# One kept sum ahead of the next pair's weight sums, and token differences on VectorE instead of GpSimd

## The chip, the core and the metric

The kernel runs on one core of one Trainium2 chip. The time is device microseconds of the core from start to end of one execution; lower is better. A core has TensorE (matmuls, with its weight loads), VectorE, ScalarE, GpSimd, and SyncE, which here issues the transfers from and to HBM. Each engine works through its own instructions in order, and waits on semaphores that the other engines raise. In the profile they are PE (PEld for weight loads), DVE, ACT, POOL and SP.

## What is computed

One inference step of a two-layer decoder trunk, for one prompt of 1024 tokens and 32 sample tokens (8 sequences of 4), 1056 tokens together, model width 1024. Layer 0 mixes by windowed attention and a recurrent state, layer 1 by a gated recurrence; each layer then runs an MLP with 4096 hidden features:

```python
h = rmsnorm(x, p['norm_mlp'][layer])
x = x + (jnp.square(jax.nn.relu(h @ p['mlp_up'][layer])) @ p['mlp_down'][layer]).astype(dt)
```

The change lies in the up product `h @ mlp_up` of both MLPs, and there in its first step only.

## The kernel before

The residual stream `x` stays in SBUF, feature-major: 8 tiles of 128 features by 1056 tokens. All matrix products are made in three matmuls from a high and a low part of each operand (high by high, high by low, low by high), so every operand is first split: its copy in the matmul type is the high part, and the difference to the full value the low part.

The 32 tiles of 128 hidden features are taken in 16 pairs. A pair is a 2 by 2 block product (two feature halves by two token halves), made as seven block products instead of eight, P1 to P7, with sums of blocks as operands. On the weight side the sums are S1 to S4 (`weight_sum`, L684 in the profile), made by VectorE anew for every pair; ScalarE makes the high parts of all seven weight operands (`weight_high`, L697) and GpSimd the low parts (`weight_low`, L705). On the token side the operands stay the same for all 16 pairs, so they are made once, in the first pair: the plain halves (high parts L856 and L872, low parts L1021, called `lo0` to `lo7`), T2 and T3 (L1007 and L1011, low parts L1016), T1 (token half 1 minus token half 0 of four feature tiles, L737), B22 (high L880, low L1062), and T4 (L1071 and L1077, high L951, low L1115). ScalarE scales T1 by the norm's gain as it makes its high part (L941), and VectorE makes its low part (L1068). The tokens' squares are summed on VectorE too (`add`, L1030, labels `acc`); TensorE sums them over the features (L819) and ScalarE forms the norm's factor (`rms`), which is applied only to the results.

TensorE takes the products of a pair in the order P1, P2, P6, P7, P5, P3, P4 (L770), each as two halves of the tokens, 12 matmuls of 264 columns each. Banks are shared: P1, P6, P5 and P3 add up in one pair of banks, one behind the other, and ScalarE keeps copies of its contents on the way (`keep`, L902, labels `a`, `b`, `c`). P7 and P4 add up in another. VectorE then makes the four quadrants (`quadrant`): "11" from P2's bank and `a`, "22" from P7's and `c`, "12" from the shared bank alone, "21" from P4's and `b`. A quadrant is one addition (`q`, L1091), where there is a kept part, and one clamp and scaling (`r`, L1096), and ScalarE squares it (`square_out`, L912). All four go through one buffer `ff_r`, so each waits for the square of the one before.

What the change touches waits as follows. P4 waits for `q22`, since it goes on in the bank that `q22` reads, and for its operands. P1 of the next pair waits for `r12`, the last reader of the shared bank. P2 waits for `lo7`, P6 for `lo_T2_3`, P5 for `lo_T1_3` and for the low part of weight 5, P3 for `c`. ScalarE's copy of `c`'s second half stands behind its wait for T4's first half. GpSimd's differences wait for the last product of the layer before.

The order on every engine is written out by hand. On VectorE, in the first pair: T2 and T3 of the last feature tile in two halves, between the residual adds of the product before (L3813, in the second MLP with a scaling L3810 ahead); `lo7`; the low parts of T2 and T3; the last squares' sum; S4; the low parts of B22; those of T1; T4; quadrant "11"; the low parts of T4; S1, S2, S3 of the second pair; quadrants "22" and "12"; S4 of the second pair; quadrant "21". ScalarE makes the high parts of the second pair's weights 6, 7 and 5 between the squares of "11" and "22". SP loads a weight tile pair ahead, once the low parts and sums made from the buffer's old contents are there.

Of the kernel before, what the change touches and what calls it, by code (L numbers as in the profile page):

```python
# [10 lines left out]
ALU = mybir.AluOpType  # L11
# [5 lines left out]
KC = D // P  # L17
# [4 lines left out]
NT = 3  # L22
# [48 lines left out]
class Plan:  # L71
# [27 lines left out]
    def at(self, label, i=None, lag=0):  # L99

        return self.sem(label), self.value(label, i, lag)
# [42 lines left out]
class Kernel:  # L144
# [80 lines left out]
    def split_weight(self, pool, n, slot, slots=None):  # L225

        plan = self.plan
        raw = self.w_raw[:, :]
        hi, lo = (w.rearrange("p k c -> p (k c)") for w in (slots or self.slots)[slot])
        pool.wait_ge(self.sem("w_loaded"), (n + 1) * 16)  # L230
        s = plan.steps["pool"]
        pool.tensor_tensor(hi, raw, self.zeros, ALU.add).then_inc(s.sem, s.step())  # L232
        pool.wait_ge(s.sem, n * 2 + self.pool_first + 1)
        pool.tensor_tensor(lo, raw, hi.bitcast(F32), ALU.subtract).then_inc(s.sem, s.step())  # L234
# [255 lines left out]
class MLP:  # L490
# [208 lines left out]
    def weight_low(self, pool, w, p):  # L699

        K, n, at = self.K, self.n, self.K.plan.at
        s = K.plan.steps["split"]
        hi, lo = (flat(t) for t in self.block[p])
        pool.wait_ge(*at(f"act.{n}.{w}.hi{p}"))
        pool.tensor_tensor(lo, self.weight(w, p), hi.bitcast(F32), ALU.subtract).then_inc(s.sem, s.step(f"split.{n}.{w}.lo{p}"))  # L705
# [24 lines left out]
    def pool(self, pool):  # L730
        K, n, at = self.K, self.n, self.K.plan.at
        s = K.plan.steps["split"]
        for p in (1, 2, 6, 7):
            self.weight_low(pool, 0, p)
        pool.wait_ge(*at(f"pe.{self.out.n}.out{KC - 1}.{NT - 1}"))
        for j in range(4):
            pool.tensor_tensor(self.full(5, j), self.tokens(j, 1), self.tokens(j, 0), ALU.subtract)\  # L737
                .then_inc(s.sem, s.step(f"split.{n}.T1_{j}"))
        for p in (5, 3, 4):
            self.weight_low(pool, 0, p)  # L740
        for w in range(1, self.PAIRS):
            for p in (1, 2, 6, 7, 5, 3, 4):
                self.weight_low(pool, w, p)
        for g in range(self.GROUPS):
            for q in range(2):
                self.down_split(pool, g, q)
# [182 lines left out]
    def act(self, act):  # L929
        K, n, at = self.K, self.n, self.K.plan.at  # L930
        s = K.plan.steps["act"]

        def keep_both(w, m):
            for tp in range(2):
                self.keep(act, w, m, tp)

        self.act_rows(act)
        keep_both(0, 0)
        for j in range(4):
            act.wait_ge(*at(f"split.{n}.T1_{j}"))  # L940
            act.activation(self.high(5, j), self.full(5, j), ACT.Copy, scale=self.gain_of(j))\  # L941
                .then_inc(s.sem, s.step(f"act.{n}.hi_T1_{j}"))
        self.weight_high(act, 0, 5)
        self.weight_high(act, 0, 3)
        keep_both(0, 1)
        self.weight_high(act, 0, 4)
        self.act_root(act)
        for tp in range(2):
            self.keep(act, 0, 2, tp)
            act.wait_ge(*at(f"dve.{n}.T4_{tp}"))  # L950
            act.activation(self.far[:, :, 2, 0, tp], self.far_full[:, :, 2, 1, tp], ACT.Copy)\  # L951
                .then_inc(s.sem, s.step(f"act.{n}.hi_T4_{tp}"))
        for p in (1, 2):
            self.weight_high(act, 1, p)
        self.square_out(act, 0, "11")
        for p in (6, 7, 5):
            self.weight_high(act, 1, p)
        for where, p in (("22", None), ("12", 3), (None, 4), ("21", None)):
            if where:
                self.square_out(act, 0, where)  # L960
            if p:
                self.weight_high(act, 1, p)
        for w in range(1, self.PAIRS - 1):
            keep_both(w, 0)
            for p in (1, 2):
                self.weight_high(act, w + 1, p)
            self.square_out(act, w, "11")
            keep_both(w, 1)
            for p in (6, 7):
                self.weight_high(act, w + 1, p)  # L970
            keep_both(w, 2)
            self.weight_high(act, w + 1, 5)
            self.square_out(act, w, "22")
            self.square_out(act, w, "12")
            for p in (3, 4):
                self.weight_high(act, w + 1, p)
            self.square_out(act, w, "21")
        w = self.PAIRS - 1
        keep_both(w, 0)
        self.square_out(act, w, "11")  # L980
        keep_both(w, 1)
        keep_both(w, 2)
        self.square_out(act, w, "22")
        self.square_out(act, w, "12")
        for q in range(2):
            self.u_high(act, 0, q)
        self.square_out(act, w, "21")
        for g in range(1, self.GROUPS):
            for q in range(2):
                self.u_high(act, g, q)  # L990
        act.preload_act_table_set("natural_log_exp_and_others")
        for t in range(self.after.STEPS + self.after.LATE + 1):
            self.after.act_step(act, t)


    def dve_step(self, dve, k, c):

        K, n, at = self.K, self.n, self.K.plan.at
        s = K.plan.steps["dve"]
# [14 lines left out]
        def lower(p, j, name):  # L1014
            lo = self.low(p, j)
            dve.tensor_tensor(lo, self.full(p, j), self.high(p, j).bitcast(F32), ALU.subtract)\  # L1016
                .then_inc(s.sem, s.step(f"dve.{n}.lo_{name}_{j}"))
# [7 lines left out]
        def add(k):  # L1025
            dve.wait_ge(*at(f"act.{n}.sq{k}"))
            if k > 1:
                dve.wait_ge(*at(f"dve.{n}.acc{k - 1}"))
            src = self.sq_last if k == KC - 1 else self.sq
            dve.tensor_tensor(self.rstd[:, :], self.rstd[:, :], src[:, :], ALU.add).then_inc(s.sem, s.step(f"dve.{n}.acc{k}"))  # L1030
# [24 lines left out]
        for p, name in ((6, "T2"), (7, "T3")):  # L1055
            dve.wait_ge(*at(f"act.{n}.hi_{name}_3.1"))
            lower(p, 3, name)
        add(7)
        self.weight_sum(dve, 0, 4)
        for j in range(4):  # L1060
# [47 lines left out]
    def dve(self, dve):  # L1108
        K, n, at = self.K, self.n, self.K.plan.at
        s = K.plan.steps["dve"]  # L1110
        self.quadrant(dve, 0, "11")
        for tp in range(2):
            dve.wait_ge(*at(f"act.{n}.hi_T4_{tp}"))
            lo = self.far[:, :, 2, 1, tp]
            dve.tensor_tensor(lo, self.far_full[:, :, 2, 1, tp], self.far[:, :, 2, 0, tp].bitcast(F32), ALU.subtract)\  # L1115
                .then_inc(s.sem, s.step(f"dve.{n}.lo_T4_{tp}"))
        for w in range(self.PAIRS - 1):
            if w:
                self.quadrant(dve, w, "11")
            for m in (1, 2, 3):  # L1120
                self.weight_sum(dve, w + 1, m)
            self.quadrant(dve, w, "22")
            self.quadrant(dve, w, "12")
            self.weight_sum(dve, w + 1, 4)
            self.quadrant(dve, w, "21")
        w = self.PAIRS - 1
        for where in ("11", "22", "12"):
            self.quadrant(dve, w, where)
        for q in range(2):
            self.u_low(dve, 0, q)  # L1130
        self.quadrant(dve, w, "21")
        for g in range(self.GROUPS):
            for t in range(KC * NT):
                k, c = self.order(g, t)
                dve.wait_ge(*at(f"pe.{n}.d{g}.{k}.{c}"))
                if t == 0:
                    dve.wait_ge(K.plan.dve_done, K.plan.before(f"dve.{n}.d{g}.add0.0"))
                cols = slice(c * TC, (c + 1) * TC)
                dve.tensor_tensor(K.x[:, k, cols], K.x[:, k, cols], K.psum[:, t % self.RING, 0:TC], ALU.add)\  # L1139
                    .then_inc(s.sem, s.step(f"dve.{n}.d{g}.add{k}.{c}"))  # L1140
                if g == self.GROUPS - 1:
                    self.after.dve_step(dve, t)
                elif t in (7, 14):
                    self.u_low(dve, g + 1, t // 7 - 1)
        for t in range(KC * NT, KC * NT + self.after.LATE + 3):
            self.after.dve_step(dve, t)
# [3159 lines left out]
```

## Time and profile before

| | |
|---|---|
| runs, median (lowest to highest) | 3409.13 us (3400.35 to 3410.41), 3 runs |
| profiled execution, its time | 3413.17 us |
| profiled execution, its span | 3411.4 us |
| granted TensorE clock, mean | 0.977 |
| TensorE busy | 3261.3 us (96%) |
| VectorE busy | 1966.3 us (58%) |
| ScalarE busy | 1003.6 us (29%) |
| GpSimd busy | 1048.2 us (31%) |

The span runs from the first to the last instruction of the profiled execution; its time has a little more around it. Busy shares are means over the whole program, whose stages have different limits. A granted clock of 1.00 is TensorE at 2.4 GHz, 0.50 at 1.2 GHz.

### The profile page before, as it was taken

The page shows a single profiled execution, that of the slowest core. Times are in us where ns is not written, and L with a number is a line of the kernel's source. Part 1 is how long each engine was busy: PE and PEld are TensorE (multiplying, and loading weights), DVE is VectorE, ACT ScalarE, POOL GpSimd, SP SyncE. Part 2 cuts the span into 40 slices and gives each one's busy share as a digit, 9 for nine tenths or more (in the row PEclk, how much of TensorE's full clock was granted, in tenths as well). Part 3 has the DMA queues.
Part 4 walks back from the last instruction along what each step waited for, and adds up shares of the span by engine and source line. Part 5 has one row for each costly group of instructions (what it writes and reads, how often), then busy time and mean ns, then how long its engine had stood idle before and what let it go on. Part 6 is the DMA issues. An engine that isn't in the chain of part 4 may idle for free.

```text
span 3411.4 us, 71544 instructions
## 1 busy us (share of the span) xinstructions
PE 3261.3 (96%) x30948; PEld 3095.1 (91%) x30948; DVE 1966.3 (58%) x3052; ACT 1003.6 (29%) x1989; POOL 1048.2 (31%) x552
## 2 busy tenths in 40 slices
PE   7999889999998998999999989999999899999998
PEld 7998768888887888999999989999988899999998
DVE  5112864764665657444566684566556844456667
ACT  3344123342332334444100032221222444420002
POOL 3322110110113024444443333222212544444331
PEclk9999889998999999999999999999999999999999
DMA  5113630010011111233422201111122122343221
GB/s 167 58 57 107 189 120 13 23 35 15 23 35 53 60 48 63 101 103 114 143 95 81 100 32 50 66 62 58 58 88 87 57 101 101 108 151 101 82 95 70
DMA packets 100492, 270.56 MB, mean 79 GB/s; under 512 B 11272, under 2 KB 44724, under 8 KB 100056
## 3 DMA queue, kind: packets, MB, share of 16 engines
q1 hardware_dynamic: 55792, 190.60, 16.5%
q10 hardware_dynamic: 44392, 75.42, 6.4%
q8 instruction: 246, 4.03, 0.5%
q14 instruction: 62, 0.51, 0.0%
HBM read 201.17 MB, written 67.17 MB: 79 GB/s over the span
## 4 chain that ended last, share of the span: by engine, by line
PE 56%; DVE 3%; issue 1%; DMA 1%; ACT 0%; POOL 0%; ACTq 0%; DVEq 0%
PE psum L802 21%; PE psum L770 18%; PE psum L247 12%; PE psum L3423 2%; DMA act_lo<-c_lo 1%; DVE c_ks L3665 0%; PE psum L3468 0%; PE psum L3479 0%; PE psum L3461 0%; PE psum L3478 0%; PE psum L3406 0%; DVE nm_acc L325 0%; DVE x L1139 0%; DVE end_acc L325 0%; PE psum L3420 0%
## 5 line engine op out<-in xcount | busy, mean ns | idle before, releaser
L247 PE MATMUL psum<-act_hi,w_hi 128*128 128x352 f32 x2088 | 705.6, 338 | 26.0 <-DVE act_lo L342 10.7
L247 PE MATMUL psum<-act_hi,w_lo 128*128 128x352 f32 x2088 | 678.1, 325 | 0.0
L247 PE MATMUL psum<-act_lo,w_hi 128*128 128x352 f32 x2088 | 677.6, 325 | 0.0
L232 POOL TENSOR_TENSOR w_hi<-w_raw,derived 128x1024 fp32r<-128x1024 f32 x87 | 171.5, 1971 | 1438.7 <-PE psum L247 1324.1
L1139 DVE TENSOR_TENSOR x<-x,psum 128x352 f32<-128x352 f32 x768 | 391.6, 519 | 249.3 <-PE psum L802 249.0
L802 PE MATMUL psum<-ff_u_hi,w_hi 128*128 128x352 f32 x1536 | 498.1, 324 | 4.4 <-DVE ff_u_lo L1105 4.4
L802 PE MATMUL psum<-ff_u_lo,w_hi 128*128 128x352 f32 x1536 | 496.1, 323 | 0.0
L802 PE MATMUL psum<-ff_u_hi,w_lo 128*128 128x352 f32 x1536 | 495.9, 323 | 0.0
L247 PEld LDWEIGHTS psum<-act_hi,w_hi 128*128 128x128 f32 x2088 | 398.2, 191 | 54.0 <-issue 15.1
L247 PEld LDWEIGHTS psum<-act_lo,w_hi 128*128 128x128 f32 x2088 | 399.8, 191 | 2.2
L247 PEld LDWEIGHTS psum<-act_hi,w_lo 128*128 128x128 f32 x2088 | 398.7, 191 | 0.0
L770 PE MATMUL psum<-ff_near,ff_w_hi 128*128 128x264 f32 x2048 | 379.4, 286 | 6.8 <-issue 4.7
L770 PEld LDWEIGHTS psum<-ff_near,ff_w_hi 128*128 128x128 f32 x2048 | 320.6, 190 | 7.6 <-issue 4.8
L770 PE MATMUL psum<-ff_far,ff_w_hi 128*128 128x264 f32 x1536 | 286.5, 287 | 13.1 <-DVE ff_r L1091 12.2
L802 PEld LDWEIGHTS psum<-ff_u_hi,w_hi 128*128 128x128 f32 x1536 | 290.0, 189 | 5.3 <-issue 5.0
L770 PE MATMUL psum<-ff_near,ff_w_lo 128*128 128x264 f32 x1024 | 292.6, 286 | 0.0
L802 PEld LDWEIGHTS psum<-ff_u_lo,w_hi 128*128 128x128 f32 x1536 | 290.1, 189 | 0.6 <-issue 0.2
L802 PEld LDWEIGHTS psum<-ff_u_hi,w_lo 128*128 128x128 f32 x1536 | 290.4, 189 | 0.0
L770 PEld LDWEIGHTS psum<-ff_far,ff_w_hi 128*128 128x128 f32 x1536 | 240.7, 191 | 13.7 <-issue 12.6
L726 POOL TENSOR_TENSOR w_hi<-ff_raw,derived 128x1024 fp32r<-128x1024 f32 x64 | 123.2, 1925 | 419.1 <-PE psum L802 395.2
L926 ACT ACTIVATE ff_u_hi<-ff_u_raw 128x1056 fp32r<-128x1056 f32 x64 | 66.4, 1080 | 583.4 <-PE psum L802 553.5
L234 POOL TENSOR_TENSOR w_lo<-w_raw,w_hi 128x1024 fp32r<-128x1024 f32 x87 | 223.4, 2568 | 6.8
(508 smaller groups left out, 5690.1 us busy)
## 6 DMA issues: line engine op xcount, KB each, us to landing
ff_raw<-mlp SPq DMA_DIRECT2D x128, 512.0 KB, 4.2
w_raw<-weights SPq DMA_DIRECT2D x87, 512.0 KB, 3.7
u<-ff_stage SPq DMA_DIRECT2D x64, 528.0 KB, 3.0
ff_u_raw<-u SPq DMA_DIRECT2D x64, 528.0 KB, 4.7
s_cache<-cache_a ACTq DMA_DIRECT2D x32, 512.0 KB, 6.7
kv<-a_qkv ACTq DMA_DIRECT2D x12, 528.0 KB, 2.7
x<-x_in ACTq DMA_DIRECT2D x8, 528.0 KB, 5.2
y<-end_y SPq DMA_DIRECT2D x12, 352.0 KB, 2.4
```

The costliest lines, as they stand in the source:

```text
L232: pool.tensor_tensor(hi, raw, self.zeros, ALU.add).then_inc(s.sem, s.step())
L234: pool.tensor_tensor(lo, raw, hi.bitcast(F32), ALU.subtract).then_inc(s.sem, s.step())
L247: last = pe.matmul(out, w[:, k, :], h[:, k, cols], start=(start and k == ks[0] and m == 0), stop=(stop and k == ks[-1] and m == 2))
L726: pool.tensor_tensor(hi, raw, K.zeros, ALU.add).then_inc(s.sem, s.step(f"split.{n}.d{g}.hi{q}"))
L770: last = pe.matmul(out, weight[:, k], h[:, tp], start=(p in self.FRESH and k == 0 and t == 0), stop=(k == 3 and t == 2), skip_group_check= ...
L802: last = pe.matmul(out, w[:, k, :], u[:, cols], start=(q == 0 and m == 0), stop=(q == 1 and m == 2))
L926: act.activation(self.u_place(g, q)[0], self.u_raw[(2 * g + q) % 4][:, :], ACT.Copy)\
L1139: dve.tensor_tensor(K.x[:, k, cols], K.x[:, k, cols], K.psum[:, t % self.RING, 0:TC], ALU.add)\
L3423: last = pe.matmul(ps[64 * half:64 * half + 64, bank, 64 * b:64 * b + 64], k[:, t], q[:, t], start=True, stop=True)
```

## The change

Three things change, in the first pair of each MLP only. VectorE makes quadrant "22" of pair 0 ahead of S1, S2 and S3 of pair 1 instead of behind them. ScalarE squares it ahead of the high parts of pair 1's weights 6, 7 and 5. And the four differences T1 are formed by VectorE, between the low parts of T3 and the last squares' sum, and no longer by GpSimd between its splits of weights 7 and 5.

```diff
@@ MLP.pool
         for p in (1, 2, 6, 7):
             self.weight_low(pool, 0, p)
-        pool.wait_ge(*at(f"pe.{self.out.n}.out{KC - 1}.{NT - 1}"))
-        for j in range(4):
-            pool.tensor_tensor(self.full(5, j), self.tokens(j, 1), self.tokens(j, 0), ALU.subtract)\
-                .then_inc(s.sem, s.step(f"split.{n}.T1_{j}"))
         for p in (5, 3, 4):
@@ MLP.act
         for j in range(4):
-            act.wait_ge(*at(f"split.{n}.T1_{j}"))
+            act.wait_ge(*at(f"dve.{n}.T1_{j}"))
...
         self.square_out(act, 0, "11")
+        self.square_out(act, 0, "22")
         for p in (6, 7, 5):
             self.weight_high(act, 1, p)
-        for where, p in (("22", None), ("12", 3), (None, 4), ("21", None)):
-            if where:
-                self.square_out(act, 0, where)
-            if p:
-                self.weight_high(act, 1, p)
+        self.square_out(act, 0, "12")
+        for p in (3, 4):
+            self.weight_high(act, 1, p)
+        self.square_out(act, 0, "21")
@@ MLP.dve_step
             lower(p, 3, name)
+        for j in range(4):
+            dve.tensor_tensor(self.full(5, j), self.tokens(j, 1), self.tokens(j, 0), ALU.subtract)\
+                .then_inc(s.sem, s.step(f"dve.{n}.T1_{j}"))
         add(7)
@@ MLP.dve
         for w in range(self.PAIRS - 1):
             if w:
                 self.quadrant(dve, w, "11")
+            if w == 0:
+                self.quadrant(dve, w, "22")
             for m in (1, 2, 3):
                 self.weight_sum(dve, w + 1, m)
-            self.quadrant(dve, w, "22")
+            if w:
+                self.quadrant(dve, w, "22")
             self.quadrant(dve, w, "12")
```

## Rows read from the trace of the kernel before

**Rows 1.** TensorE's waits, whole run: us in total, times, longest.

```profile
PE psum L770 <- DVE ff_r L1091: 12.2, 2, 6.5
...
PE psum L770 <- issue: 4.7, 1, 4.7
...
PE psum L770 <- POOL ff_far_full L737: 2.1, 1, 2.1
```

**Rows 2.** Stretches, first MLP: length, PE/PEld/DVE/ACT/POOL busy, PEclk, DMA share, GB/s.

```profile
1324.20:1329.60 5.40, 5.40 (x25) 5.40 (x26) 3.34 (x3) 2.31 (x4) 4.11 (x4) 0.50 0.24 90
...
1329.60:1633.00 303.40, 303.40 (x2489) 303.40 (x2489) 137.13 (x160) 128.78 (x247) 151.18 (x104) 1.00 0.31 109
```

**Rows 3.** TensorE's timeline: start, us, engine, line, tiles, count [idle before <- releaser].

```profile
1324.17 0.78 PE L770 MATMUL psum<-ff_far,ff_w_hi 128*128 128x264 f32 x2 [6.50 <-DVE ff_r L1091]
...
1329.58 0.48 PE L770 MATMUL psum<-ff_near,ff_w_hi 128*128 128x264 f32 x2
...
2712.40 0.78 PE L770 MATMUL psum<-ff_far,ff_w_hi 128*128 128x264 f32 x2 [5.75 <-DVE ff_r L1091]
...
2716.81 0.41 PE L770 MATMUL psum<-ff_near,ff_w_hi 128*128 128x264 f32 x2
```

**Rows 4.** VectorE's timeline, first MLP.

```profile
1293.53 1.00 DVE L1007 SCALAR_TENSOR_TENSOR ff_near_full<-x,vec,ff_side 128x264 f32<-128x264 f32 x1
...
1300.03 1.25 DVE L1030 TENSOR_TENSOR ff_rstd<-ff_rstd,ff_sq_last 128x1056 f32<-128x1056 f32 x1
...
1304.52 5.88 DVE L1068 SCALAR_TENSOR_TENSOR ff_far<-ff_far_full,vec,ff_far 128x528 fp32r<-128x528 f32 x4
...
1313.15 2.43 DVE L1077 TENSOR_TENSOR ff_far_full<-ff_far_full,ff_near 128x1056 f32<-128x1056 f32 x2
...
1320.27 1.75 DVE L684 TENSOR_TENSOR ff_s<-ff_raw 128x512 f32<-128x512 f32 x1
...
1323.32 0.70 DVE L1091 TENSOR_TENSOR ff_r<-psum,ff_c 128x528 f32<-128x528 f32 x1
1324.06 1.33 DVE L1096 SCALAR_TENSOR_TENSOR ff_r<-ff_r,ff_rstd 128x528 f32<-128x528 f32 x1
```

**Rows 5.** VectorE's timeline, second MLP.

```profile
2680.78 1.56 DVE L1007 SCALAR_TENSOR_TENSOR ff_near_full<-x,vec,ff_side 128x264 f32<-128x264 f32 x1
...
2683.75 0.52 DVE L3810 TENSOR_TENSOR psum<-psum,out_rstd 128x352 f32<-128x352 f32 x1
...
2684.93 1.60 DVE L1007 SCALAR_TENSOR_TENSOR ff_near_full<-x,vec,ff_side 128x264 f32<-128x264 f32 x1
2686.56 0.49 DVE L1011 SCALAR_TENSOR_TENSOR ff_near_full<-x,vec,ff_near_full 128x264 f32<-128x264 f32 x1
...
2687.65 1.32 DVE L1016 TENSOR_TENSOR ff_near<-ff_near_full,ff_near 128x528 fp32r<-128x528 f32 x2
2688.89 1.25 DVE L1030 TENSOR_TENSOR ff_rstd<-ff_rstd,ff_sq_last 128x1056 f32<-128x1056 f32 x1
...
2693.37 2.80 DVE L1068 SCALAR_TENSOR_TENSOR ff_far<-ff_far_full,vec,ff_far 128x528 fp32r<-128x528 f32 x4
...
2698.93 4.51 DVE L1077 TENSOR_TENSOR ff_far_full<-ff_far_full,ff_near 128x1056 f32<-128x1056 f32 x2
...
2708.51 1.74 DVE L684 TENSOR_TENSOR ff_s<-ff_raw 128x512 f32<-128x512 f32 x1
...
2711.55 0.70 DVE L1091 TENSOR_TENSOR ff_r<-psum,ff_c 128x528 f32<-128x528 f32 x1
```

**Rows 6.** GpSimd's timeline, both MLPs.

```profile
1292.90 6.03 POOL L737 TENSOR_TENSOR ff_far_full<-x 128x528 f32<-128x528 f32 x4 [1.41 <-PE psum L247]
1303.92 1.82 POOL L705 TENSOR_TENSOR ff_w_lo<-ff_s,ff_w_hi 128x512 fp32r<-128x512 f32 x1 [5.00 <-ACT ff_w_hi L697]
...
2694.98 5.08 POOL L705 TENSOR_TENSOR ff_w_lo<-ff_s,ff_w_hi 128x512 fp32r<-128x512 f32 x1 [8.74 <-ACT ff_w_hi L697]
```

**Rows 7.** ScalarE's timeline, second MLP.

```profile
2691.76 2.62 ACT L941 ACTIVATE ff_far<-ff_far_full,vec 128x528 fp32r<-128x528 f32 x4
```

## The prediction

> **What bounds the kernel now.** I read the list of TensorE's waits first. Its up-phase lines (L770) are few: two waits for VectorE's kept sum `ff_r` (12.2 us together, the longest 6.5), one of 4.7 us whose releaser the profile does not name, and one of 2.1 us put down to GpSimd's differences [rows 1]. Then the table of stretches: in the 303 us behind the first pair of the first MLP TensorE is busy in all of them, at the full clock, and in the 5.4 us ahead of them it is busy too but at a granted clock of 0.50 [rows 2]. So this stage is bound by TensorE but for its first pair, and whatever starts the second pair's P1 earlier is kept to the end. The second MLP repeats the pattern once, so there are two places in the program.
>
> TensorE's own timeline gives the places [rows 3]. P4 of pair 0 starts at 1324.17 and 2712.40 after 6.50 and 5.75 us of idling; the next pair's P1 starts at 1329.58 and 2716.81. VectorE's timeline shows what P4 waits for: the kept sum `q22` (L1091 with `ff_c`) at 1323.32, ending 0.15 us before P4 starts [rows 4], and at 2711.55 [rows 5]. VectorE has no idle time marked on any of these rows: from the last residual add to `q22` it is a chain of back-to-back work, and its length sets P4. The other two long waits (2.1 and 4.7 us) are P2's, for `lo7` (L1021), in the same VectorE chain.
>
> **The reorder.** `q22` now goes ahead of the sums S1, S2 and S3 of the next pair. From S1's start to `q22`'s start is 1323.32 - 1320.27 = 3.05 us [rows 4] and 2711.55 - 2708.51 = 3.04 us [rows 5]. Does `q22` cost the same there? S1 took 1.75 us in that place, with GpSimd's next two splits still running; `q22`, which reads PSUM, took 0.70 [rows 4]. I take 0.70; the other end is 1.75, or 1.05 us less gain per MLP. The Trainium skill, "SBUF — State Buffer", section "Who interferes with whom", says that a VectorE instruction with two SBUF inputs contends with a GpSimd one that reads SBUF, and that one with at most one SBUF input does not. By that rule too the price is 0.70; without it the full bound of 1.75 would stay open, since no row here has `q22` start beside a split that already runs.
>
> **GpSimd's differences go.** Its four took 6.03 us from 1292.90 [rows 6], and VectorE's instructions beside them are slow. First MLP: from L1007 at 1293.53 to the last squares' sum (L1030) at 1300.03 is 6.50 us [rows 4]. Undisturbed, the same steps take 0.51 (L1007, priced by the equal-sized L1011's 0.49 with its gap) and 2688.89 - 2686.56 = 2.33 from L1011 on [rows 5]: 2.84. Freed: 3.66 us. Second MLP: 2680.78 to 2683.75 is 2.97 where 0.51 + 0.49 would do, and 2684.93 to 2686.56 is 1.63 where 0.51 would do [rows 5]: 1.97 + 1.12 = 3.09 us freed. ScalarE's half-tile copies inside this stretch could take over as the limit; the rows of the second MLP from 2686.56 on run undisturbed with those copies in them, so 2.33 already holds them.
>
> **VectorE's differences come.** Four 128x528 operations on two SBUF operands. Two of the same shape (L1016) start 2687.65 and the next instruction 2688.89: 0.62 each, so four cost 2.48 us [rows 5]. They stand between `lo_T3_3` and the last squares' sum, where GpSimd has nothing to do: its next split starts at 1303.92 after 5.00 us of idling, and at 2694.98 [rows 6]. If they were disturbed as L1007 was at 2684.93 (1.60 us for half the size), four would cost 6.4 or more; nothing runs there to do it, so I take 2.48 and keep part of the rest for the range.
>
> Net on VectorE: 3.66 - 2.48 = 1.18 us and 3.09 - 2.48 = 0.61 us earlier at L1030 and for everything behind it. So no consumer of the moved work is late: the row sum, S4, the B22 lows all start earlier than before. ScalarE's copies of the differences started at 2691.76 [rows 7]; the differences end near 2688.3 now, and ScalarE, freed of about 3 us of waiting itself, comes at about 2688.8. They are covered by some 0.5 us; if that cover went, a late copy would be late by that alone, and the low parts behind it start only 4 us later.
>
> **What collides next.** GpSimd's three splits (weights 5, 3, 4) met VectorE's L1068 in the first MLP (5.88 us for four) and L1077 in the second (4.51 for two), and in each the other row was undisturbed (2.80 and 2.43) [rows 4, 5]: 3.08 and 2.08 us. They come about 1.3 to 3 us earlier now, as do VectorE's operations. I leave the cost as it is; bounds are nothing, or 1.0 us more (the gap between the two MLPs). It can also hit GpSimd: one split took 5.08 us where another took 1.82 [rows 6].
>
> **P4 starts** 3.05 + 1.18 = 4.23 us earlier in the first MLP (1319.94) and 3.04 + 0.61 = 3.65 in the second (2708.75). TensorE can take that: it idled 6.50 and 5.75 there. P2's waits shrink too (`lo7` ends about 2.5 us earlier in the first MLP, where 2.1 were waited, and 3.1 in the second, where 4.7 become 1.6), but that is not added: P4 still waits for VectorE, so this time only moves P1 to P3 ahead of it.
>
> **The clock.** Undisturbed, a product (24 matmuls) takes 303.4 / 2489 x 24 = 2.92 us [rows 2]. P4 took 1329.58 - 1324.17 = 5.41 and 2716.81 - 2712.40 = 4.41 [rows 3]: the half clock cost 2.49 and 1.49. Idling of about 3.5 us is left ahead of P4 in the first MLP and 3 to 5 in the second, so I expect the clock to fall still, at the cheaper price of 1.49 in both: 1.00 gained in the first, nothing in the second. Bounds are 0 and 2.49 each.
>
> **Sum.** 4.23 + 1.00 + 3.65 = 8.9 us. The profiled execution, 3413.17 us with a span of 3411.4, becomes 3404.3. It lies 4.0 above the median of the runs, 3409.13; taken from that, 3400.2. The rest of the edit costs nothing: ScalarE's square of "22" now precedes its copies of the next pair's weights 6, 7 and 5, which P1 and P2 of that pair cover with 5.8 us. SP's transfers keep their order and conditions.
>
> **The rivals.**
> 1. *A new wait: `r12`.* P1 of pair 1 may not start before `r12` has emptied bank 0, and S1 to S3 now stand between `q22` and `r12`. In the first MLP: the low parts end at 1320.27 - 1.18 = 1319.09, then 0.74 for `q22` with its gap, 0.70 (as `q22`) to 1.33 (the row at 1324.06) for its second step, 2.00 (S1 at 0.70) to 3.05 for the sums, 0.70 for `r12`: 1323.2 to 1324.9 [rows 4]. P4 ends at 1324.4 if the clock falls, so mostly hidden. In the worst case P1 starts at 1324.9, a gain of 4.7; the second MLP by the same steps (2707.90 + 5.82 = 2713.7) gains 3.1. Sum 7.8: 3401.3. The best case caps the upside at 6.4 and 4.8.
> 2. *More than forecast*: the splits no longer meet VectorE (3.08 and 2.08 more), or the clock stays up. With all of it: 6.4 + 3.08 + 4.8 + 2.08 = 16.4 us, 3392.7. For it: the splits do reach VectorE at another point. Against: five splits still have to run beside a VectorE that never idles.
> 3. *The gain is spent*: splits or their copies cost VectorE 1.0 more per MLP, and the half clock costs 2.49 in both: 4.23 - 1.0 + 3.65 - 1.0 - 1.0 = 4.9 us, 3404.2; with dearer differences down to 1 us, 3408.
> 4. *Slower: the clock.* With shorter idling but more of it (ahead of P5, P3 and P4), the clock could fall and stay down through P4, P1 and P2 of the next pair, at 2.49 each: 7.5 us where 2.49 and 1.49 were paid. That takes 5.0 and 6.0, against 4.23 and 3.65: 3.1 us slower, 3412.2. It decides from a half-clock stretch of more than 13.4 us (twice 2.49 + 4.23). Against: the stretches here last 5.4 us or less [rows 2].
> 5. *Hidden anyway*: the second pair waits for something else, such as its weights, and nothing moves: 3409. Against: 303 us without a TensorE wait behind it.
>
> **How the numbers follow.** What a measurement of this kernel can tell from no change is about 0.3%, 10.2 us, so faster by that means below 3398.9. Forecast, saving 6 to 11 us (3398 to 3403): 0.50. Rival 1: 0.13. Rival 2 (11 to 16.4 us): 0.17. Rival 3 (1 to 6 us): 0.13. Rival 4: 0.04. Rival 5: 0.03. The range runs from rival 2's end to rival 3's, 3392.7 to 3408. Faster by over 0.3%: all of rival 2 and a third of the forecast, 0.34; slower by over 0.3%: 0.03, since rival 4's own price is below that bound; the rest, 0.63, within it.
>
> **What would show it.** The row `ff_r<-psum,ff_c` (L1091) starts ahead of the three L684 rows, 0.70 us long; TensorE's waits for it sum to 6 to 8 us, not 12.2; the 2.1 us wait is gone and the 4.7 is about 1.6. No GpSimd operation lies between the splits of weights 7 and 5. Eight new VectorE subtractions take about 0.7 us each; L1007, L1011 and L1021 ahead of them are back at 0.5, 0.5 and 0.76. P4 lasts 4.4 us or less; the pair after has no TensorE wait. I am wrong if L1068, L1077 or the differences lengthen, if P1 waits for `r12`, or if the half clock runs on.

## The result, and the profile after

The changed kernel takes 3392.65 us (median of 20 runs, 3388.80 to 3404.59); the kernel before, run beside it, takes 3404.11 us (median of 20 runs, 3397.81 to 3423.29). The ratio is 0.9962, with a 95% interval from 0.9951 to 0.9973: faster by 0.27 to 0.49%. The forecast was 3400.2 us with a range from 3392.7 to 3408.0, so the time lies 0.05 us under the range's low end.

The profiled execution takes 3389.58 us, its span is 3387.8, and the mean granted clock 0.984; before it was 3413.17, 3411.4 and 0.977. Lines have moved: L770 is now L766, L1091 is L1090, L1096 is L1095, L1030 is L1026, L1068 is L1067, L1077 is L1076, L1115 is L1114. The differences stood at L737 on GpSimd; now they are L1055 on VectorE.

TensorE's waits in the changed kernel (total us, times, longest), which answer to [rows 1]:

```profile
PE psum L766 <- DVE ff_r L1090: 6.2, 2, 3.1
...
PE psum L766 <- POOL ff_w_lo L705: 3.6, 2, 1.8
...
PE psum L766 <- issue: 1.5, 1, 1.5
```

The waits for the kept sum went from 12.2 to 6.2 us. The wait of 2.1 us is gone and the one of 4.7 is 1.5. One wait is new: 1.8 us in each MLP for GpSimd's low part of weight 5. TensorE's timeline, both MLPs, which answers to [rows 3] (P1 of pair 0 stands first in each MLP, P4 and the next P1 last):

```profile
1275.32 0.40 PE L766 MATMUL psum<-ff_near,ff_w_hi 128*128 128x264 f32 x2
...
1292.70 0.51 PE L766 MATMUL psum<-ff_far,ff_w_hi 128*128 128x264 f32 x2 [1.79 <-POOL ff_w_lo L705]
...
1301.93 0.53 PE L766 MATMUL psum<-ff_far,ff_w_hi 128*128 128x264 f32 x2 [3.12 <-DVE ff_r L1090]
...
1306.46 0.41 PE L766 MATMUL psum<-ff_near,ff_w_hi 128*128 128x264 f32 x2
...
2658.66 0.40 PE L766 MATMUL psum<-ff_near,ff_w_hi 128*128 128x264 f32 x2
...
2687.16 0.48 PE L766 MATMUL psum<-ff_far,ff_w_hi 128*128 128x264 f32 x2 [3.12 <-DVE ff_r L1090]
...
2691.69 0.41 PE L766 MATMUL psum<-ff_near,ff_w_hi 128*128 128x264 f32 x2
```

Absolute times can't be compared between two profiles, since the stages ahead vary by more than 20 us (shown further down). So the first pair is measured from its own P1. P4 starts 1301.93 - 1275.32 = 26.61 us behind P1 and the next pair 31.14 us behind it; before it was 31.51 and 36.92. In the second MLP it is 28.50 and 33.03, where 32.29 and 36.70 stood. The two pairs became 5.78 and 3.67 us shorter: 9.45 us, against 8.9 in the forecast.

Stretches of the changed kernel, first MLP, P4 and the 303.5 us behind it, which answer to [rows 2] (length; busy time of PE, PEld, DVE, ACT, POOL; granted clock; DMA share; GB/s):

```profile
1301.93:1306.46 4.53, 4.53 (x25) 4.53 (x26) 4.44 (x6) 2.83 (x5) 1.84 (x3) 0.62 0.00 0
1306.46:1610.00 303.54, 303.54 (x2492) 303.54 (x2491) 134.34 (x161) 129.85 (x249) 154.14 (x106) 1.00 0.32 110
```

P4 still loses part of the clock (0.62 granted, 0.50 before), and behind it TensorE is busy without a gap as before: what the first pair gains is kept. VectorE's timeline, first MLP, which answers to [rows 4]:

```profile
1276.19 0.49 DVE L1003 SCALAR_TENSOR_TENSOR ff_near_full<-x,vec,ff_side 128x264 f32<-128x264 f32 x1
...
1279.05 2.56 DVE L1055 TENSOR_TENSOR ff_far_full<-x 128x528 f32<-128x528 f32 x4
1281.52 1.25 DVE L1026 TENSOR_TENSOR ff_rstd<-ff_rstd,ff_sq_last 128x1056 f32<-128x1056 f32 x1
...
1283.29 2.80 DVE L1061 SCALAR_TENSOR_TENSOR ff_far<-x,vec,ff_far 128x528 fp32r<-128x528 f32 x4
1286.01 2.80 DVE L1067 SCALAR_TENSOR_TENSOR ff_far<-ff_far_full,vec,ff_far 128x528 fp32r<-128x528 f32 x4
1288.73 2.80 DVE L1070 SCALAR_TENSOR_TENSOR ff_far_full<-x,vec,ff_near 128x528 f32<-128x528 f32 x4
1291.56 4.47 DVE L1076 TENSOR_TENSOR ff_far_full<-ff_far_full,ff_near 128x1056 f32<-128x1056 f32 x2
...
1296.68 1.08 DVE L1095 SCALAR_TENSOR_TENSOR ff_r<-ff_r,ff_rstd 128x528 f32<-128x528 f32 x1
...
1301.09 0.69 DVE L1090 TENSOR_TENSOR ff_r<-psum,ff_c 128x528 f32<-128x528 f32 x1
1301.82 1.04 DVE L1095 SCALAR_TENSOR_TENSOR ff_r<-ff_r,ff_rstd 128x528 f32<-128x528 f32 x1
1302.78 0.68 DVE L684 TENSOR_TENSOR ff_s<-ff_raw 128x512 f32<-128x512 f32 x1
```

Four things are to be seen. L1003 takes 0.49 us where L1007 took 1.00: nothing disturbs it now. The four differences start at 1279.05 and the sum behind them at 1281.52: 2.47 us. The kept sum (1301.09) stands ahead of the weight sums (1302.78). And the low parts of T1 (L1067) take 2.80 us, not 5.88, while T4 (L1076) takes 4.47, not 2.43: the collision has moved. GpSimd's timeline, both MLPs, shows the other side of it and answers to [rows 6]:

```profile
1285.12 7.52 POOL L705 TENSOR_TENSOR ff_w_lo<-ff_s,ff_w_hi 128x512 fp32r<-128x512 f32 x1 [10.97 <-ACT ff_w_hi L697]
...
1297.91 4.39 POOL L705 TENSOR_TENSOR ff_w_lo<-ff_raw,ff_w_hi 128x512 fp32r<-128x512 f32 x2 [0.71 <-ACT ff_w_hi L697]
...
2670.36 7.53 POOL L705 TENSOR_TENSOR ff_w_lo<-ff_s,ff_w_hi 128x512 fp32r<-128x512 f32 x1 [12.15 <-ACT ff_w_hi L697]
```

The split of weight 5 took 1.82 us in the first MLP and 5.08 in the second [rows 6]; it takes 7.52 and 7.53 now.

### The profile page after: what moved, and what is told of

Read it like the earlier page. It is cut to its first block, busy times and chain, and to the rows that moved or that the text cites. A ratio compares the mean times of both kernels' runs of the same rounds, so it can differ in the third digit from the quotient of the medians.

```text
span 3387.8 us, 71544 instructions
## 1 busy us (share of the span) xinstructions
PE 3245.1 (96%) x30948; PEld 3079.2 (91%) x30948; DVE 1955.3 (58%) x3060; ACT 1002.8 (30%) x1989; POOL 1046.3 (31%) x544
## 4 chain that ended last, share of the span: by engine, by line
PE 77%; DVE 7%; issue 2%; ACT 1%; DMA 1%; POOL 0%; ACTq 0%; DVEq 0%
PE psum L798 21%; PE psum L247 19%; PE psum L766 18%; PE psum L2411 2%; PE psum L3425 2%; PE psum L2428 1%; PE psum L2199 1%; PE psum L2385 1%; PE psum L2465 1%; PE psum L2327 1%; PE psum L2398 1%; PE psum L2431 1%; DMA act_lo<-c_lo 1%; DVE c_ks L3667 1%; DVE s_sc L1865 0%
## 5 line engine op out<-in xcount | busy, mean ns | idle before, releaser
L766 PE MATMUL psum<-ff_near,ff_w_hi 128*128 128x264 f32 x2048 | 376.6, 285 | 2.8 <-issue 1.5
L766 PEld LDWEIGHTS psum<-ff_near,ff_w_hi 128*128 128x128 f32 x2048 | 317.9, 188 | 3.8 <-issue 3.4
L766 PE MATMUL psum<-ff_far,ff_w_hi 128*128 128x264 f32 x1536 | 285.8, 287 | 9.8 <-DVE ff_r L1090 6.2
L766 PE MATMUL psum<-ff_near,ff_w_lo 128*128 128x264 f32 x1024 | 291.1, 284 | 0.0
L766 PEld LDWEIGHTS psum<-ff_far,ff_w_hi 128*128 128x128 f32 x1536 | 240.2, 190 | 10.6 <-issue 6.6
```

The costliest lines, as they stand in the source:

```text
L766: last = pe.matmul(out, weight[:, k], h[:, tp], start=(p in self.FRESH and k == 0 and t == 0), stop=(k == 3 and t == 2), skip_group_check= ...
```

## The experiments

The theory is that the change is worth what its two first pairs show, 9.5 to 10 us, by four parts: the reorder (3.05 us in each MLP), the differences' move (1.18 and 0.61), a smaller collision, and a shorter P4 in the first MLP, whose clock falls less. The rival is that something more was gained ahead of the MLPs, since the runs differ by 11.5 us and the profiled spans by 23.6.

| kernel | P4 behind P1, first / second MLP | next pair behind P1 | ratio to before, 95% interval |
|---|---|---|---|
| before | 31.51 / 32.29 | 36.92 / 36.70 | |
| e1, e10: before, again | 31.52 / 32.29, 31.51 / 32.28 | 36.93 / 36.62, 36.92 / 37.41 | 0.9996 (0.9982 to 1.0009), 1.0005 (0.9992 to 1.0019) |
| changed | 26.61 / 28.50 | 31.14 / 33.03 | 0.9962 (0.9951 to 0.9973) |
| e2, e9: changed, again | 26.61 / 28.27, 26.59 / 27.92 | 31.12 / 32.74, 31.11 / 32.39 | 0.9964 (0.9947 to 0.9980), 0.9978 (0.9964 to 0.9992) |
| e3: reorder alone | 28.46 / 29.22 | 32.74 / 32.90 | 0.9979 (0.9964 to 0.9993) |
| e4: differences alone | 29.67 / 31.56 | 34.52 / 36.22 | 0.9993 (0.9979 to 1.0008) |
| e5: differences twice | 29.75 / 31.65 | 34.28 / 35.33 | a single run: 3402.07 us |
| e6: GpSimd's copy too | 30.94 / 31.88 | 36.35 / 36.40 | a single run: 3407.95 us |
| e7: a wait ahead of L1067 | 27.29 / 29.33 | 31.68 / 33.85 | a single run: 3402.38 us |
| e8: T4's low parts first | 26.00 / 27.48 | 30.52 / 30.87 | 0.9967 (0.9952 to 0.9982) |

**e1 and e2: both kernels again, not edited.**

> The kernel before, unchanged, run as if it were a new one. Theory A (the edit is worth what its two stages show, about 9.4 us, and what the medians show beyond that is scatter of single runs of the kernel before): ratio 1.000 within 0.003; in its profile the first pair takes 36.9 us in the first MLP and 36.7 in the second (from the first matmul of P1 to the first of the next pair's P1), while the stage ahead of the first MLP can differ by up to 17 us from the other profile of the same kernel. Rival B (the kernel before is reliably slow ahead of the MLPs, so the change also saves some 4 us there): its stage ahead of the first MLP repeats within 2 us the 1292.7 us of the earlier profile.

> The changed kernel again. Theory A: ratio 0.9972 (9.4 us of 3404), single runs scattered over 0.3%; first pairs of 31.1 and 33.0 us. Rival B: ratio 0.9962 again, and the stage ahead of the first MLP lies again near 1275 us where that of the kernel before lies near 1292.

Measured: e1 3403.39 us (12 runs) and e2 3393.09 (7 runs), beside 3404.75 (30 runs of the kernel before on that chip). The first pairs repeat to 0.03 us in the first MLP; the second MLP's scatters by some tenths. The stretch ahead of the first MLP doesn't repeat. Here it stands (and what lies behind it) for the first profile of the kernel before, then for e1:

```profile
0.00:1292.66 1292.66, 1206.39 (x15351) 1082.88 (x15352) 704.51 (x1112) 441.30 (x1002) 255.20 (x116) 0.96 0.20 66
1292.66:3411.40 2118.74, 2054.95 (x15599) 2012.25 (x15598) 1261.74 (x1941) 562.33 (x987) 793.03 (x436) 0.99 0.25 87
```

```profile
0.00:1284.09 1284.09, 1200.69 (x15350) 1077.20 (x15351) 704.22 (x1112) 440.57 (x1002) 256.09 (x116) 0.97 0.20 67
1284.09:3403.20 2119.11, 2056.20 (x15600) 2013.42 (x15598) 1260.38 (x1941) 562.38 (x987) 792.43 (x436) 0.99 0.25 87
```

And the same two stretches of the changed kernel, then of e2:

```profile
0.00:1275.32 1275.32, 1191.22 (x15351) 1068.60 (x15351) 703.61 (x1112) 440.81 (x1002) 256.14 (x116) 0.98 0.21 67
1275.32:3387.80 2112.48, 2053.92 (x15600) 2010.61 (x15598) 1251.68 (x1949) 562.02 (x987) 790.14 (x428) 0.99 0.26 88
```

```profile
0.00:1297.22 1297.22, 1214.33 (x15350) 1088.14 (x15351) 704.39 (x1112) 440.69 (x1002) 255.38 (x116) 0.96 0.20 66
1297.22:3407.70 2110.48, 2055.51 (x15600) 2012.14 (x15598) 1253.09 (x1949) 561.85 (x987) 788.98 (x428) 0.99 0.26 88
```

The first row of each is work that the change doesn't touch. The same changed kernel took 1275.32 us for it once and 1297.22 another time, with the same matmuls and the same busy time of the other engines, but at a granted clock of 0.98 and 0.96. So most of the 23.6 us between the two spans, 17.3 us, lies in this stretch and is scatter, no property of the change. Behind P1 the changed kernel needs 2112.5 and 2110.5 us, the kernel before 2118.7 and 2119.1. That is 7.4 us between the means, less than the pairs show, since the work behind them scatters too: the stretch behind the second MLP's up product took 387.1 us in three of these four profiles and 388.6 in the first one of the changed kernel, and the stretch between the two up products 1043.0 to 1044.8 over all profiles of both kernels.

**e3 and e4: each half alone.** In e3 GpSimd keeps the differences and only the order changes; in e4 the order stays and only the differences move. As edits of the changed kernel, without ScalarE's part of them:

```diff
# e3
+        pool.wait_ge(*at(f"pe.{self.out.n}.out{KC - 1}.{NT - 1}"))
+        for j in range(4):
+            pool.tensor_tensor(self.full(5, j), self.tokens(j, 1), self.tokens(j, 0), ALU.subtract)\
...
-        for j in range(4):
-            dve.tensor_tensor(self.full(5, j), self.tokens(j, 1), self.tokens(j, 0), ALU.subtract)\
...
# e4
...
-            if w == 0:
-                self.quadrant(dve, w, "22")
             for m in (1, 2, 3):
                 self.weight_sum(dve, w + 1, m)
-            if w:
-                self.quadrant(dve, w, "22")
+            self.quadrant(dve, w, "22")
```

> Only the reorder: the kept sum ahead of the three weight sums, its square moved on ScalarE; GpSimd still makes the differences. By my sum P4 starts 3.05 and 3.04 us earlier than before and its half clock costs 1.0 less in the first MLP: first pairs of 32.9 and 33.7 us, 7.1 us together, ratio 0.9979. P2 still waits 2.1 and 4.7 us. Rival (the two halves only work together, since TensorE waits for something else once one is gone): less than 4 us together, ratio above 0.9988.

> Only the differences: VectorE forms them, GpSimd does not, the kept sum stays behind the weight sums. By my sum P4 starts 1.18 and 0.61 us earlier: first pairs of about 35.7 and 36.1 us, ratio 0.9995; P2's waits shrink to nothing and 1.5 us. Rival (VectorE's 2.48 us more work outweighs what GpSimd's absence gives back, as VectorE's chain sets P4): P4 0.5 to 2.5 us later than before in both, ratio 1.0005 to 1.0015.

Measured: e3 3399.45 us and e4 3401.15 (12 runs each). The reorder alone starts P4 31.51 - 28.46 = 3.05 us earlier in the first MLP and 32.29 - 29.22 = 3.07 in the second, as forecast to 0.03 us, and shortens the two pairs by 4.18 + 3.80 = 8.0 us, not 7.1: in the second MLP P4 ran at the full clock behind 2.67 us of idling. The differences alone start P4 1.84 and 0.73 us earlier and shorten the pairs by 2.40 + 0.48 = 2.9, more than forecast in the first MLP, where the split of weight 5 takes 7.52 us as in the changed kernel. Together the halves give 10.9 us, a little more than both at once (9.5 to 10). Neither rival holds.

Most of the gain is the reorder. It stays clear of 1 in e3's interval; e4's, from 0.9979 to 1.0008, can't tell its 2.9 us (2.9 of 3405, a ratio of 0.9991) from nothing.

**e5: VectorE makes the differences twice. e6: GpSimd makes them too,** into a place that nobody reads; both keep the changed kernel otherwise.

```diff
# e5
+        for j in range(4):
+            dve.wait_ge(*at(f"dve.{n}.T1_first_{j}"))
+            dve.tensor_tensor(self.full(5, j), self.tokens(j, 1), self.tokens(j, 0), ALU.subtract)\
+                .then_inc(s.sem, s.step(f"dve.{n}.T1_{j}"))
# e6
+        pool.wait_ge(*at(f"pe.{self.out.n}.out{KC - 1}.{NT - 1}"))
+        for j in range(4):
...
+            pool.tensor_tensor(self.quarter(self.stage[:, 1], j % 2), self.tokens(j, 1), self.tokens(j, 0), ALU.subtract)\
+                .then_inc(s.sem, s.step(f"split.{n}.spare_{j}"))
```

> The changed kernel with VectorE's four differences made twice in a row (the second set overwrites the first with the same values). If VectorE's chain sets P4, P4 starts 2.48 us later than in the changed kernel, 29.1 and 31.0 us behind P1, each difference taking 0.70. Rival (VectorE has slack there, and P4's earlier start came from the reorder alone): P4 stays at 26.6 and 28.5.

> The changed kernel with GpSimd making the four differences as well, into a place that nobody reads, where it made them before. If GpSimd's operations beside it are what lengthened VectorE's instructions, L1007, L1017 and L1012 lengthen again, the last squares' sum starts 3.7 and 3.1 us later than in the changed kernel, and P4 too (30.3 and 31.6 us behind P1). Rival (ScalarE's copies or the end of the product before lengthened them): no change.

VectorE's timeline of e5, first MLP:

```profile
1287.46 2.56 DVE L1055 TENSOR_TENSOR ff_far_full<-x 128x528 f32<-128x528 f32 x4
1289.94 2.56 DVE L1059 TENSOR_TENSOR ff_far_full<-x 128x528 f32<-128x528 f32 x4
...
1294.18 5.88 DVE L1065 SCALAR_TENSOR_TENSOR ff_far<-x,vec,ff_far 128x528 fp32r<-128x528 f32 x4
```

The first four cost 1289.94 - 1287.46 = 2.48 us, the forecast's term to the hundredth. P4 came 3.14 and 3.15 us later than in the changed kernel, not 2.48, because the shift let the splits meet other instructions: L1065 is 5.88 us long here, where the changed kernel has 2.80, and T4 and the first result behind it are undisturbed again. That is 3.08 us lost where the changed kernel loses 2.41 (2.04 at T4, 0.37 at the first result), and 2.48 + 0.67 = 3.15.

VectorE's timeline of e6, first MLP, and in the second fence GpSimd's row beside it:

```profile
1287.31 0.99 DVE L1009 SCALAR_TENSOR_TENSOR ff_near_full<-x,vec,ff_side 128x264 f32<-128x264 f32 x1
...
1296.28 1.24 DVE L1032 TENSOR_TENSOR ff_rstd<-ff_rstd,ff_sq_last 128x1056 f32<-128x1056 f32 x1
```

```profile
1286.69 6.01 POOL L739 TENSOR_TENSOR ff_stage<-x 128x528 f32<-128x528 f32 x4 [1.41 <-PE psum L247]
```

Beside GpSimd's 6.01 us L1009 takes 0.99 us, as in the kernel before, where the changed kernel has 0.49. The squares' sum (L1032) starts 9.84 us behind P1 (11.48 in the second MLP), where the changed kernel has 6.20 and 8.11: GpSimd's four subtractions cost VectorE 3.64 and 3.37 us though nobody waits for them. Doing the same four itself costs it 2.48. That is the change's second half, shown by itself; the forecast had 3.66 and 3.09. P4 comes 4.33 us later in the first MLP, 0.7 more than the sum, as the splits meet other instructions there too, and 3.38 in the second.

**e7: one wait of VectorE on itself, ahead of T1's low parts.**

```diff
+        dve.wait_ge(*at(f"dve.{n}.lo_B22_3"))
         for j in range(4):
             dve.wait_ge(*at(f"act.{n}.hi_T1_{j}"))
```

> The changed kernel with one more wait on VectorE, between the B22 lows (L1061) and the T1 lows, on VectorE's own last result. If GpSimd's split of weight 5 takes 7.5 us because VectorE's instructions follow each other without a gap, it gets in at the wait now and takes under 2.5 us, P5's wait for it (1.8 us) goes or becomes one for VectorE, and the T1 lows lengthen from 2.80 to between 4.9 and 5.9 us as in the first MLP of the kernel before; P4 stays within 1 us of 26.6 and 28.5. Rival (it is held by something else): 7.5 us again, 2.80 again.

VectorE's timeline of e7, first MLP, and in the second fence GpSimd's:

```profile
1295.48 2.81 DVE L1061 SCALAR_TENSOR_TENSOR ff_far<-x,vec,ff_far 128x528 fp32r<-128x528 f32 x4
1298.32 5.76 DVE L1068 SCALAR_TENSOR_TENSOR ff_far<-ff_far_full,vec,ff_far 128x528 fp32r<-128x528 f32 x4
...
1306.83 2.43 DVE L1077 TENSOR_TENSOR ff_far_full<-ff_far_full,ff_near 128x1056 f32<-128x1056 f32 x2
```

```profile
1297.32 2.10 POOL L705 TENSOR_TENSOR ff_w_lo<-ff_s,ff_w_hi 128x512 fp32r<-128x512 f32 x1 [10.96 <-ACT ff_w_hi L697]
```

A gap of 0.03 us (1298.29 to 1298.32) was enough: the split takes 2.10 us, not 7.52, and the collision is back on T1's low parts, 5.76 where the changed kernel had 2.80, with T4 (L1077) back at 2.43. P5 waits 1.06 us, by the times now for T1's low parts (they end at 1304.08, P5 starts at 1304.18). P4 starts 0.68 and 0.83 us later than in the changed kernel; 27.29 us behind P1 in the first MLP is what the forecast had, 31.51 - 4.23 = 27.28. So the 0.67 us by which the first MLP beat the forecast come from where the splits get in.

**e8: T4's low parts ahead of the first result, the first pair's results in another order.**

```diff
-        self.quadrant(dve, 0, "11")
         for tp in range(2):
             dve.wait_ge(*at(f"act.{n}.hi_T4_{tp}"))
...
+        self.quadrant(dve, 0, "22")
+        self.weight_sum(dve, 1, 1)
+        self.quadrant(dve, 0, "12")
+        self.weight_sum(dve, 1, 2)
+        self.quadrant(dve, 0, "11")
```

> The changed kernel with VectorE's first pair in another order: the T4 lows ahead of quadrant 11, then quadrant 22, S1, quadrant 12, S2, quadrant 11, S3, S4, quadrant 21; ScalarE's squares follow, and the first store of the first pair waits for the square of 11. P4 needs the T4 lows and the kept sum of 22, but nothing of quadrant 11, so it starts the 1.7 us of that quadrant earlier or a little more (24.5 to 24.9 and 26.4 to 26.8 us behind P1); with less than 1.5 us of idling ahead of it the clock stays up and P4 takes 2.9 us. First pairs of about 27.6 and 29.3 us, 7 us less than the changed kernel, ratio about 0.9950. Rival (the wait only moves: the next pair's P1 waits for quadrant 12, whose buffer passes through the square of 22 first): less than 2 us better than the changed kernel, ratio 0.996 to 0.997.

Measured: 3399.05 us (11 runs; 3410.51 for the kernel before, 16 runs). P4 starts 0.61 and 1.02 us earlier than in the changed kernel, not 1.7, and the two pairs are only 0.62 + 2.16 = 2.8 us shorter, not 7. VectorE's timeline of e8, first and second MLP:

```profile
1315.37 4.60 DVE L1114 TENSOR_TENSOR ff_far<-ff_far_full,ff_far 128x1056 fp32r<-128x1056 f32 x2
1319.89 0.69 DVE L1091 TENSOR_TENSOR ff_r<-psum,ff_c 128x528 f32<-128x528 f32 x1
...
2700.38 1.70 DVE L1114 TENSOR_TENSOR ff_far<-ff_far_full,ff_far 128x1056 fp32r<-128x1056 f32 x1 [0.56 <-ACT ff_far L947]
2702.66 1.26 DVE L1114 TENSOR_TENSOR ff_far<-ff_far_full,ff_far 128x1056 fp32r<-128x1056 f32 x1 [0.59 <-ACT ff_far L947]
```

Moved ahead, the low parts meet the splits (4.60 us, 3.48 in the changed kernel), and in the second MLP they wait for ScalarE's copies (0.56 and 0.59). The stretch from P4 to the next P1 in e8, both MLPs:

```profile
1320.74:1325.26 4.52, 4.52 (x25) 4.52 (x25) 4.13 (x6) 1.87 (x3) 1.12 (x2) 0.62 0.00 0
...
2704.69:2708.08 3.39, 3.15 (x24) 2.96 (x25) 3.39 (x4) 0.76 (x2) 2.08 (x2) 1.00 0.00 0
```

In the first MLP, behind an idling of 2.51 us, the clock still fell (0.62). In the second it stayed up in P4, but it had fallen in P5 already (4.55 us at 0.62, behind 1.78 us of idling), so the short idling of 0.56 us isn't shown to be the reason. Nor does the second MLP keep what its first pair gained. TensorE's timeline shows two waits in the next pair that the changed kernel doesn't have:

```profile
2715.44 0.48 PE L766 MATMUL psum<-ff_near,ff_w_hi 128*128 128x264 f32 x2 [1.27 <-ACT ff_a L898]
2725.35 0.48 PE L766 MATMUL psum<-ff_far,ff_w_hi 128*128 128x264 f32 x2 [0.90 <-ACT ff_c L898]
```

From its P1 to its last matmul the up product takes 338.1 and 341.0 us in e8, 338.6 and 340.5 in the changed kernel: the wait has moved on. By its interval e8 can't be told from the changed kernel.

**e9 and e10: both kernels a third time, on one chip.**

> The changed kernel a third time, for the 3 us by which its medians lie lower than its two first pairs explain (12.4 us against 9.6 us). Theory A (scatter ahead of the MLPs, where nothing is changed): ratio about 0.9972, and the first matmul of the first MLP anywhere between 1275 and 1297 us. Rival B (the changed program is also faster ahead of the MLPs): ratio about 0.9963 and that matmul near 1279 us.

> The kernel before a third time, as the control beside it: ratio 1.000 within 0.0015; its first pairs 36.9 and 36.7 us; its first matmul of the first MLP between 1275 and 1297 us under theory A, near 1284 or later under rival B.

Measured: e9 3397.81 us and e10 3408.57 (12 runs each), beside 3407.13 (23 runs). The three ratios of the changed kernel are 0.9962, 0.9964 and 0.9978; those of the kernel before to itself 0.9996 and 1.0005. The means of three profiles give pairs of 36.92 and 36.91 us before, 31.12 and 32.72 after: 5.80 + 4.19 = 10.0 us, a ratio of 0.9971, which lies in all three intervals. The first MLP's P1 came at 1281.35 in e9 and 1283.05 in e10, and at 1275.32 to 1297.22 in the three profiles of the changed kernel, as theory A had it; behind P1 the means of three are 2120.2 us before and 2111.0 after, 9.2 us apart. The lowest runs beside each other, 3397.81 and 3388.80, differ by 9.0. So the theory stands. A small extra gain ahead of the MLPs can't be excluded at this scatter, but nothing measured asks for one.

## Why the prediction came out as it did

**The base failed.** The step was "It lies 4.0 above the median of the runs, 3409.13; taken from that, 3400.2". That median was of three runs. The same kernel has a median of 3404.11 in the 20 runs beside the changed one, 3404.75 in 30 on another chip, 3407.13 and 3410.51 in 23 and 16 on others, and its single runs go from 3397.30 to 3423.29. Beside the changed kernel the base was 5.0 us lower than the step had it. From 3404.11 the same sum gives 3404.11 - 8.9 = 3395.2, and the same bounds give 3387.7 to 3403.0, which holds the 3392.65. The range held bounds for each term of the change and none for the base, which was the least certain number in it; the three runs' own spread, 3400.35 to 3410.41, was there to be read.

Between the medians lie 11.5 us, 2.6 more than the sum. The first pairs account for 0.6 of that in the first profile and 1.1 in the means of three; the rest lies within the interval, and its cause is not shown. The forecast gave 0.63 to a difference within 0.3% and 0.34 to a gain beyond it; the median gain is 0.38%, with 0.27 to 0.49 as its interval.

**The reorder** held: 3.05 and 3.07 us in e3, forecast 3.05 and 3.04. The kept sum's price beside a split that already runs was the open point, 0.70 or 1.75. It took 0.69 (from 1301.09), while GpSimd's two splits ran from 1297.91 for 4.39 us. By the Trainium skill, "SBUF — State Buffer", section "Who interferes with whom", a VectorE instruction with at most one SBUF input, outside its 2-port modes, doesn't contend with GpSimd: the rows agree, since the next one, L1095 with two, took 1.04, and 0.71 undisturbed (L1096 at the first result in the kernel before). The trace before could have closed the point: there the second MLP's `q11`, of the same form, starts beside a split that already runs. VectorE's row, then GpSimd's:

```profile
2703.36 0.70 DVE L1091 TENSOR_TENSOR ff_r<-psum,ff_a 128x528 f32<-128x528 f32 x1
```

```profile
2702.27 2.33 POOL L705 TENSOR_TENSOR ff_w_lo<-ff_raw,ff_w_hi 128x512 fp32r<-128x512 f32 x1
```

**The differences** held: the squares' sum starts 6.20 us behind P1 where it was 7.37, 1.17 us earlier (forecast 1.18), and 8.11 in the second MLP where it was 8.78 [rows 5], 0.67 (0.61). ScalarE's copies did not become late: what is behind them on VectorE, L1067, runs undisturbed at 2.80 us.

**The collision was mis-sized.** "I leave the cost as it is" meant 3.08 us in the first MLP. It moved to T4 and cost 4.47 - 2.43 = 2.04 there and 1.08 - 0.71 = 0.37 at the first result: 2.41, so 0.67 less, and P4 starts 4.90 us earlier, not 4.23. The price is the new wait of P5 for weight 5's low part (1.8 us), which lies ahead of P4's wait and costs nothing. In the second MLP P4 starts 3.79 us earlier (4.02 and 4.37 in e2 and e9), forecast 3.65. That L1077 lengthens was one of the forecast's signs of being wrong, and in the first MLP it did, 2.43 to 4.47; but L1068 shortened by more.

**The clock** came as argued in the first MLP and, in one profile of three, in the second. In that profile TensorE idles 3.12 us ahead of P4 in both, P4 runs partly at the lower clock, and it takes 4.53 us (forecast 4.41): 0.88 gained in the first MLP, 0.12 lost in the second. So 4.90 + 0.88 + 3.79 - 0.12 = 9.45. In the second MLP of e2 and e9 the clock fell in P5 instead, behind 1.78 us of idling, and P4, behind 1.01 and 0.99, ran at the full clock. In the changed kernel's first profile P5 kept the full clock behind the same 1.78. Nor does the length of the idling ahead of P4 alone decide it, as the forecast took it: in e5's second MLP P4 idled 3.45 us and kept the clock. Its stretch from P4 to the next P1:

```profile
2701.70:2705.38 3.68, 3.15 (x25) 2.97 (x25) 3.59 (x6) 1.98 (x4) 0.98 (x2) 1.00 0.00 0
```

What decides where the clock falls stays open.

**The rivals.** Rival 1's wait exists, where the clock stays up in P4. That is the second MLP of e2 and e9. TensorE's timeline of e2, VectorE's kept sum in the second fence, and in the third the stretch of P5 and that from P4 to the next P1:

```profile
2708.60 0.48 PE L766 MATMUL psum<-ff_far,ff_w_hi 128*128 128x264 f32 x2 [1.01 <-POOL ff_w_lo L705]
...
2713.07 0.48 PE L766 MATMUL psum<-ff_near,ff_w_hi 128*128 128x264 f32 x2 [1.29 <-DVE ff_r L1095]
```

```profile
2707.74 0.71 DVE L1090 TENSOR_TENSOR ff_r<-psum,ff_c 128x528 f32<-128x528 f32 x1 [0.37 <-ACT ff_stage L908]
```

```profile
2699.96:2704.51 4.55, 4.55 (x24) 4.55 (x25) 4.51 (x4) 1.36 (x2) 4.47 (x2) 0.62 0.00 0
...
2708.60:2713.07 4.47, 3.18 (x25) 3.00 (x25) 4.38 (x6) 1.98 (x4) 1.77 (x2) 1.00 0.00 0
```

The profile puts P4's wait down to GpSimd, but `q22` ended at 2708.45, 0.15 us before P4 starts, as in the kernel before, so it was again the kept sum. The next P1 then waits 1.29 us for `r12` (1.30 in e9), and from P4 to it 4.47 us pass, about as many as with the fallen clock. So the full clock in P4 gains nothing there. Rival 2 is what the time looks like, 11.5 us between the medians, but its mechanism gave only 0.67 of its 7.5 us; the pairs' 9.5 to 10 lie in the forecast's own band of 6 to 11. Rivals 3 to 5 did not show: no half-clock stretch runs on, and the pair after has no wait.

## What to carry to other kernels

Take the base of a forecast from as many runs as there are and put its scatter into the range: a change of 9 us is smaller than the 25 us between the extreme runs of one kernel, and two traces of such a change are compared from a common instruction onward, not by their spans. An operation that GpSimd makes "for free" beside a busy VectorE has a price on VectorE; measure it, since here it was higher than the operation itself. When a result is waited for, first ask which work ahead of it in its engine's order nobody waits for yet.

## What the runs showed of the hardware

A GpSimd instruction with two SBUF inputs can be held for long by VectorE: the split of weight 5 took 7.52 us while VectorE ran 2.80 + 2.80 us of instructions of 0.7 us back to back (L1067, L1070) and the rest of L1061, and ended 1.1 us behind the gap of 0.03 us with which L1076 follows L1070 (1291.53 to 1291.56). From there on both were slow: L1076 took 4.47 us, not 2.43, and the next two splits 2.30 and 2.32. The Trainium skill, "SBUF — State Buffer", section "SBUF: two separate sides", says that whichever instruction starts first has the shared ports for the whole instruction and the other is blocked. The rows agree that one is blocked, but it stayed blocked through some ten instructions, not one; here the measurement decides. It happened in every first pair of the changed kernel (six of six in three profiles) and of e4 and e8, and e7's added gap ended it. In the first MLP of the kernel before and of e6, and in e5, the split got in without such a gap, so what decides it there stays open.

Four 128x528 subtractions cost VectorE 2.48 us when it makes them and 3.64 and 3.37 us when GpSimd makes them beside it (e5, e6).
